# Attention units: a later unit's scores moved ahead of the filler, and the filler divided 5 to 3

### Which function is being tuned?

```python
s_c = jnp.einsum('bghqd,bgnd->bghqn', qc, kc) * scale
p_c = _masked_softmax(s_c, cmp_end[None, :] <= t[:, None])
o_c = jnp.einsum('bghqn,bgnd->bghqd', p_c.astype(vc.dtype), vc)
...
s_s = jnp.einsum('bghqd,bgqnkd->bghqnk', qc, k_sel) * scale
...
p_s = _masked_softmax(s_s, mask_s).reshape(B, G, Hg, Q_BLOCK, top_n, SLC_BLOCK)
o_s = jnp.einsum('bghqnk,bgqnkd->bghqd', p_s.astype(v_sel.dtype), v_sel)
...
s_w = jnp.einsum('bghqd,bgkd->bghqk', qc, kw) * scale
p_w = _masked_softmax(s_w, mask_w)
o_w = jnp.einsum('bghqk,bgkd->bghqd', p_w.astype(vw.dtype), vw)

return gc[..., 0:1] * o_c + gc[..., 1:2] * o_s + gc[..., 2:3] * o_w
```

### What does the change do?

In each unit, the scores of two units ahead are issued behind the first two transposes (and behind the compressed transposes or the retained values, where a unit has them), ahead of the filler, and no longer behind it. The filler's eight tiles are divided five ahead of the third transposes and three behind the fourth, where it was four and four. In `u` = 2 the compressed scores of the next head pair thereby come after the scores of unit U + 2.

```diff
                     slot = ready(pe, fn, U)
                     at_least(pe, s["cleared"], U)
-                    fill(slot, range(0, 4))
+                    if U + 2 < UNITS:
+                        score(U + 2)
+                    fill(slot, range(0, 5))
                     turn(U, 2)
                     turn(U, 3)
-                    fill(slot, range(4, KT)).then_inc(used, 1)
+                    fill(slot, range(5, KT)).then_inc(used, 1)
                     if u == 2 and i < 7:
                         compressed_scores(i + 1)
-                    if U + 2 < UNITS:
-                        score(U + 2)
                     if u % 2 == 0:
                         compressed_values(i, u // 2)
                     for kb in range(TB):
```

### What did one profiled run look like?

How to read it: one execution, slowest core, us unless ns; L and a number is a source line. 1 busy time by engine, 2 the same in 40 slices (tenths; PEclk the granted TensorE clock), 3 DMA queues, 4 the chain that set the end, 5 groups by cost and what they waited for, 6 DMA issues and landing times.

```text
span 2474.2 us, 30012 instructions
## 1 busy us (share of the span) xinstructions
PE 2293.3 (93%) x10390; PEld 1880.5 (76%) x10390; DVE 1172.7 (47%) x1936; ACT 895.6 (36%) x1528; POOL 427.8 (17%) x355
## 2 busy tenths in 40 slices
PE   5888698799999999999989799999999899999997
PEld 4766587688888888887858688888887677888885
DVE  3343644345443244443256566666666633544423
ACT  3224455333222133222123344455454543332221
POOL 1011120311110022220023400020015421211100
PEclk8976899999999999999989799999999999999999
DMA  3200122223333323333323211111225432233331
GB/s 121 85 17 0 44 61 69 70 85 100 93 93 110 94 85 94 97 97 102 101 99 119 77 53 59 56 60 54 70 88 173 134 131 95 88 101 94 108 95 60
DMA packets 63217, 212.32 MB, mean 86 GB/s; under 512 B 7104, under 2 KB 7360, under 8 KB 62752
## 3 DMA queue, kind: packets, MB, share of 16 engines
q1 hardware_dynamic: 50256, 182.08, 23.7%
q10 hardware_dynamic: 10272, 20.98, 2.4%
q0 software_dynamic: 2608, 8.19, 1.1%
HBM read 196.02 MB, written 14.68 MB: 85 GB/s over the span
## 4 chain that ended last, share of the span: by engine, by line
PE 76%; DVE 9%; ACT 6%; POOL 4%; issue 3%; DMA 1%; ACTq 0%; DVEq 0%; POOLq 0%; SPq 0%; PEldq 0%
PE bank L178 25%; PE bank L179 24%; PE bank L180 24%; POOL hid L486 2%; ACT w_hi L147 1%; PE bank L235 1%; DVE gn_r L2117 1%; PE bank L1600 1%; DVE w_lo L152 1%; ACT nprob L1715 1%; DVE xn_lo L425 1%; DVE norm_r L240 1%; DVE xg L246 1%; PE bank L610 1%; PE bank L601 0%
## 5 line engine op out<-in xcount | busy, mean ns | idle before, releaser
L152 DVE TENSOR_TENSOR w_lo<-w_raw,w_hi 128x1024 fp32r<-128x1024 f32 x337 | 461.4, 1372 | 663.4 <-ACT w_hi L147 663.0
L178 PE MATMUL bank<-xn_hi,w_hi 128*128 128x512 f32 x1656 | 663.8, 401 | 30.1 <-DVEq L864 17.8
L179 PE MATMUL bank<-xn_lo,w_hi 128*128 128x512 f32 x1656 | 653.0, 394 | 0.0
L180 PE MATMUL bank<-xn_hi,w_lo 128*128 128x512 f32 x1656 | 652.5, 394 | 0.0
L147 ACT ACTIVATE w_hi<-w_raw 128x1024 fp32r<-128x1024 f32 x337 | 353.2, 1051 | 408.7 <-PE bank L180 255.7
L178 PEld LDWEIGHTS bank<-xn_hi,w_hi 128*128 128x128 f32 x1656 | 316.0, 191 | 101.3 <-issue 31.0
L180 PEld LDWEIGHTS bank<-xn_hi,w_lo 128*128 128x128 f32 x1656 | 315.7, 191 | 67.7
L179 PEld LDWEIGHTS bank<-xn_lo,w_hi 128*128 128x128 f32 x1656 | 316.2, 191 | 62.9 <-issue 0.7
L178 PE MATMUL bank<-h_hi,w_hi 128*128 (+1 forms) x528 | 205.9, 390 | 4.1 <-DVE hid L446 3.7
L179 PE MATMUL bank<-h_lo,w_hi 128*128 (+1 forms) x528 | 205.4, 389 | 0.0
L180 PE MATMUL bank<-h_hi,w_lo 128*128 (+1 forms) x528 | 205.4, 389 | 0.0
(11 more groups left out here) (367 smaller groups left out, 3378.3 us busy)
## 6 DMA issues: line engine op xcount, KB each, us to landing
w_raw<-stream SPq DMA_DIRECT2D x337, 512.0 KB, 3.5
x<-xt SPq DMA_DIRECT2D x2, 1024.0 KB, 6.0
spill_x<-x ACTq DMA_DIRECT2D x1, 2048.0 KB, 6.5
spill_gr<-gr_out ACTq DMA_DIRECT2D x8, 256.0 KB, 2.0
spill_ga<-ga_out ACTq DMA_DIRECT2D x8, 256.0 KB, 2.0
spill_rv_hi<-rv_hi_out ACTq DMA_DIRECT2D x8, 256.0 KB, 2.5
spill_rv_lo<-rv_lo_out ACTq DMA_DIRECT2D x8, 256.0 KB, 4.9
decay<-decays POOLq DMA_DIRECT2D x8, 256.0 KB, 3.2
```

What stands on the lines that cost most here:

```text
L152: nc.vector.tensor_tensor(w_lo[:, slot, :], w_raw[:, slot % 2, :], w_hi[:, slot, :], ALU.subtract).then_inc(split_lo, 1)
L178: nc.tensor.matmul(to, a_hi, b_hi, start=start, stop=False, skip_group_check=True)
L179: nc.tensor.matmul(to, a_hi, b_lo, start=False, stop=False, skip_group_check=True)
L180: return nc.tensor.matmul(to, a_lo, b_hi, start=False, stop=stop, skip_group_check=True)
```

### What were the times without the change?

| | |
|---|---|
| median of three runs | 2473.26 us (2472.61 to 2473.47) |
| profiled execution | 2476.02 us, span 2474.2 us |
| TensorE busy over the span | 2293.3 us (93%) |
| attention units, 1417 to 1850 us | PE 409.30, DVE 273.94, ACT 216.78 us busy of 433.00 |
| granted TensorE clock in its four quarters | 0.92, 0.92, 0.94, 0.95 |
| VectorE's waits for scores there (L1816) | 5.8 us in 10 waits |
| TensorE's wait for a cleared bank there (L178, on ACT L1750) | 1.1 us in one wait |

### Did it help?

Run time went up by 1.9%.

The changed kernel takes 2521.36 us (2515.01 to 2521.74, four runs) against 2473.36 us (2472.61 to 2475.22): ratio 1.0187, 95% interval 1.0169 to 1.0205, slower by 48 us. The profiled execution was the quickest of the four, 2515.01 us with a span of 2513.2 us, so the traces account for 39.0 us between the spans. From the first transposes of unit 0 to those of unit 31 the kernel before needs 423.8 us (1417.25 to 1841.07) and the changed one 466.3 us (1414.91 to 1881.23), 42.5 us more; the rest of the program took 3.5 us less.

What follows compares the result with a forecast made beforehand. TensorE, busiest at 409.30 of 433.00 us, was taken as the limit together with each unit's ScalarE and VectorE loop. The sum was 2473.3 + 21 (rotation units) + 6 (units without rotation) = 2500 us, range 2484 to 2516.

Steps and rivals of the forecast that it cites:

- the third transposes start later: In each attention unit, scores (1.9 us) and one filler tile (0.7 us) delay the third transposes by about 2.6 us.
- Unit 1: Unit without rotation: scaling ends 5.7 us after third transposes, about 4.3 us TensorE work left; 0.7 us, eight times: 6 us.
- Unit 3, which ends with a rotation on VectorE: Loop already exposed at this unit's end; TensorE's wait there grows by the whole 2.6 us, eight times: about 21 us.
- The clock: Longer gaps may lower the granted clock and add some time; no size was given.
- The two other units: Both have compressed work behind the transposes and should stay covered; no time was added for them.
- The scores' wait for the biasing: Waits for the biased scores should be small, as the biasing follows the scaling closely.
- The way to a faster kernel: With loop slack, VectorE's 5.8 us and 1.1 us waits vanish: about 2466 us; faster by over 0.2% had chance 0.08.

### Why was the prediction partly wrong?

The four units of a head pair are numbered 0 to 3 here. The forecast was 2500 us (2484 to 2516), slower, and the measured time is 2521.36 us: the direction and the main mechanism held, the size did not.

- **Main cause, as forecast: the third transposes start later.** The change removes no matmul; it puts 2.6 us of matmuls ahead of the third transposes, and these start a loop of ScalarE and VectorE whose end releases the next first transposes. TensorE's wait for the scaling rose from 7.6 to 44.7 us over the stage. With the scores moved and the filler still divided four to four the kernel took 2501.7 us, 28 us more than before; with the filler divided five to three and the scores left in place 2484.5 us, 10.7 us more. With the scores moved and only one filler tile, not five, ahead of the third transposes it took 2477.5 us: 44 of the 48 us are gone, in part by luck, since unit 2 gained 16.6 us there, most of it at a higher granted clock. Unit 1, free of such a shift, lost 0.7 us there and 23.3 us in the changed kernel.
- **Unit 3, which ends with a rotation on VectorE: right in each unit, counted once too often.** Forecast was that the wait behind it grows by the whole 2.6 us, eight times, 21 us. The unit grew by 2.53 us, from 11.46 to 13.99 us. The chain from its third transposes to the next first ones stayed as long as before, 7.85 us after 7.92 us. Behind the last unit 3 no first transposes follow, so it is seven times, 17.7 us.
- **Unit 1: the step that failed.** The sum had 0.7 us, eight times, 6 us in all, since it took the scaling to end 5.7 us behind the third transposes as in the trace before. Unit 1 cost 23.3 us: it grew by 3.2 us, from 10.85 to 14.03 us, in seven head pairs. The last head pair, which has no further queries to split, grew by only 1.0 us (10.84 to 11.87 us); that is the loop, 0.4 us of it a wait behind the unit and 0.5 us in its own first transposes. The rest is a collision the forecast did not see: the earlier scores let ScalarE copy the next queries earlier, GpSimd's low part of them then fell on the small operations ahead of the scaling, and two of these took 1.23 and 1.08 us for 0.16 and 0.17, so that the scaling ended 7.7 us behind the third transposes. With that copy moved into an idle stretch of ScalarE, and nothing else changed, unit 1 took 12.0 us in six head pairs. In the fourth, where GpSimd's work on new keys still fell there, the operations took 1.23 and 0.97 us and unit 1 13.90 us. The kernel then took 2495.2 us, 26 us less than the changed one. Of the 20.5 us between these two traces, 12 us are unit 1; 8 us are unit 2, which ran at a higher granted clock (0.93 after 0.87) for a reason that stays open. The collision costs only because the loop is exposed, for with one filler tile ahead of the third transposes GpSimd's early work is still there and unit 1 takes 10.94 us.
- **On that collision** the Trainium skill, page "SBUF — State Buffer", section "Who interferes with whom", says that VectorE and GpSimd share a pair of ports, that whichever issues first holds it for its whole instruction, and that the other, where it needs the pair, is fully blocked. The trace agrees: in one head pair of the changed kernel GpSimd's two operations ran to 1689.75 (1686.63 + 3.12), and VectorE's held operation ended at 1689.77 (1688.69 + 1.08).
- **The clock: named, but left out of the sum.** Of the 42.5 us that the stage gained, 28.0 are waits and 4.5 are the slower first transposes of unit 1, at a clock of 1.00; the other 10 us lie in units 0 and 2, where the granted clock fell. Over the stage it was 0.90 after 0.93. The levels are 1.2 and 2.4 GHz, shown as 0.50 and 1.00; the extra time at the lower one is 2 × (475 × 0.10 − 435 × 0.07) = 34 us, whose half, 17 us, is the most that it can cost. Some 27 of the 34 us lie in unit 0, behind the wait that grew from 0.89 to 3.43 us: there the mean clock of one unit fell from 0.89 to 0.79 over 15.3 us.
- **The two other units: about right.** Units 0 and 2 changed by +0.56 and −0.42 us. Unit 0 was not quite covered: the slower first transposes of unit 1 follow a scaling that unit 0's third transposes start. Within unit 2 a wait of 0.7 us for a bank went away and the clock took some of it back.
- **The scores' wait for the biasing: right that it is small.** No such wait stands among TensorE's in the changed trace.
- **The way to a faster kernel** was that VectorE's 5.8 us of waits for scores and TensorE's 1.1 us for a cleared bank vanish while the loop stays hidden. The waits did go (none is left), but they were not what set the time, and the loop was not hidden.

The trace of the kernel before held a sign of the collision. Ahead of the first transposes that follow a rotation, GpSimd's two operations of that rotation already held the same two small operations of VectorE, for 0.98 and 1.19 us; VectorE and GpSimd at the end of a unit 3:

```profile
1579.75 0.98 DVE L1829 TENSOR_SCALAR small<-small 128x4 f32<-128x4 f32 x1
1580.77 0.18 DVE L1831 RECIPROCAL small<-small 128x4 f32<-128x4 f32 x1
1580.98 1.19 DVE L1833 TENSOR_TENSOR small<-small,gates 128x4 f32<-128x4 f32 x1
```

```profile
1579.40 1.30 POOL L1962 TENSOR_TENSOR r_swap<-r_swap,ret_s 128x512 f32<-128x512 f32 x1 [23.81 <-DVE r_swap L1896]
1580.87 1.28 POOL L1966 TENSOR_TENSOR r_qk<-r_qk,r_swap 128x512 f32<-128x512 f32 x1 [0.17 <-POOL r_swap L1962]
```

So about 1.8 us of the 7.9 us loop of unit 3 are this hold in both kernels, more than the 0.89 us that TensorE waited there before the change. No run took GpSimd's part of the rotation out of this place, so what that would give back is not shown.

What stays open: what sets the clock of unit 2, which was 0.90 with no wait ahead before the change, and 1.00, 0.90 or 0.82 behind the same wait of 2.40 us in the changed kernel; and the profiled execution was 6 us quicker than the other three of the changed kernel, and no trace shows where those spend them.

### What carries over to other kernels?

Before moving independent work ahead of an instruction that feeds other engines, measure the chain from that instruction back to the same engine and what work is left to cover it: where the chain is exposed, the moved work is paid in full, though nothing was added. Then follow everything that the moved work releases: here it freed a buffer earlier, and a helper engine's work fell on the most critical small operations of another. Look in the trace before for operations that are far longer in one place than in another of the same size: the same hold stood there.

### What did the runs show of the hardware?

- A VectorE operation on 128x4 elements that takes 0.16 us alone took 1.23 us beside GpSimd's 64x512 subtraction, and 0.16 us again when that subtraction was moved away. Its price is what was left of the other engine's operation and not its own size: each of the two held operations ended within 0.03 us behind GpSimd's. The kernel before shows the same hold behind the rotation, 0.98 and 1.19 us.
- The same matmuls of one unit took 15.23 us at a granted clock of 1.00, 16.81 us at 0.90 and 18.41 us at 0.81, each behind a wait of some 2.4 us. So a wait of this length ahead of a unit does not by itself tell its clock. In the units behind the rotation a longer wait did go with a lower clock: mostly 0.89 behind some 0.9 us, and 0.72 to 0.80 behind 3.4 us. The Trainium skill, page "TensorE: Matmul & The Clock Gate", section "Part 1: The HAM clock gate (the "warmup" mystery)", says that the array runs at 1.2 or 2.4 GHz by how busy it was; the trace agrees as to the two levels, in the changed kernel 0.50 from 1598 to 1603 us and 1.00 from 1605 to 1627 us, with fractions such as 0.81 as the mean of a longer stretch.
